# Stores on another queue, a bias on another engine, and a last block in halves: one encoder block on eight Trainium2 cores

## The chip, the cores and the metric

The kernel runs on the 8 cores of one Trainium2 chip. Each core takes 2 of the 16 sequences and runs the same program on its own data; the cores exchange nothing. The metric is the device time of the slowest core in microseconds.

## The reference

One encoder layer over x (16, 2048, 1024) in float32. Cut to what matters:

```python
a = rmsnorm(h, g_mix);  q, k, v, zu, zv = split(a @ w_in)
attn_o = windowed_gqa(q, k, v, sink)          # 8 heads, 2 kv heads, 128-blocks, window +-128, ALiBi
vv = layernorm(gelu(zv), ln_g, ln_b)
mixed = einsum('hts,bnshc->bnthc', w_s, vv) + b_s.T[None, None, :, :, None]   # 8 groups of 64 columns
sgu_o = gelu(zu) * mixed
h = h + concat(rmsnorm(attn_o), rmsnorm(sgu_o)) @ w_out
gate, val = split(rmsnorm(h, g_ffn) @ w_up)   # 2 x 2816 columns
h = h + (gelu(dwconv3(gate)) * val) @ w_down
h = h + (p @ w_ple_proj) * sigmoid(rmsnorm(h, g_ple) @ w_ple_gate)
return rmsnorm(h, g_final)
```

The bias b_s of the mixed gate has one number per group and position: within a 128-row block it is a column of 128 numbers for each of the 8 groups.

## The kernel before, in words

A core has 4096 rows, in 32 blocks of 128 (NBLK) and 16 pairs of blocks (NPAIR). There are two stages. The mixing stage computes h after the first residual, block by block, and stores it to a scratch tensor in DRAM (hmid). The feed-forward stage reads it back, in 16 windows (NW) of 256 rows.

The order of everything is written out by hand as a list of jobs. FIRST is the start, STEADY is one pair of blocks (repeated, with block numbers relative to the pair: `("SC", -1, 2)` is the third score product of the pair's first block minus one), LAST is the end of the stage, and `order()` puts the feed-forward windows behind. Each engine walks the one list and does its own part of each job, in order; an engine's instruction waits in place for semaphores, and everything behind it on that engine waits too. `banks_of` hands PSUM out in turn, two banks at a time.

Jobs of the mixing stage that matter here: KV, Q, SC (scores of one key block: matmul line 539, exponential on ScalarE line 688), MASK (the exponential times the ALiBi table, VectorE line 833), PV (probabilities times V, TensorE line 553), UVZ (the projections of the gating part, line 564, and GELU), LN_A and LN_B (its layer norm), MIX (the 128x128 position mixing, eight matmuls of line 574, then one matmul of line 578, which adds the bias as a product of a 128x128 tile with hi and lo parts of the bias and an indicator tile; VectorE line 874 multiplies the result from PSUM by the gate into sgo), NORM_SGU and NORM_ATT (ScalarE squares and sums, GpSimd takes the power and scales the rows into mrg), T (a DMA transpose of mrg, SyncE line 1151), OUT (line 598, and VectorE line 884 adds the product to x in place; this sets h_added), STORE_H (SyncE line 1158 stores the tile to hmid), LOAD_X (SyncE line 1117 loads block n+8 into the tile of block n, once its store has landed), STATS (ScalarE line 659 squares x of the next pair's blocks). GpSimd casts w_down and parts of w_up to bf16 in DRAM (CAST, lines 1058 and 1061), loads w_up for the next stage (LOAD_UP, line 1055), scales it (SCALE_UP, line 1066) and loads xT (LOAD_XT, line 1000).

In the STEADY list SyncE's part reads, for pair i: STORE_H(2i-4), T(2i-2), LOAD_X(2i+4), STORE_H(2i-3), T(2i-1), LOAD_X(2i+5).

In the feed-forward stage a window has 22 jobs U (gate and value matmuls, lines 615 and 619, the convolution's taps on ScalarE and VectorE, GELU), and then for each block DN (the down projection in two halves of 512 columns, line 628; VectorE line 927 adds it to the rows), NORM_P (ScalarE line 739 squares and sums the rows, GpSimd takes the power and writes the scaled rows as bf16 to db), TD (a DMA transpose of db to dT), G (gate product, line 637), P3 (embedding product, line 647; tanh of line 748 in place of the sigmoid; VectorE lines 933 and 936), SQ_OUT (line 752 squares for the final norm) and FINAL (VectorE line 942 and the store of the output).

## Time and profile before

| | us |
|---|---|
| median of 2 runs (1560.16, 1566.56) | 1563.36 |
| the profiled execution | 1555.21 |
| its span on the slowest core, core 7 | 1553.5 |
| its span on the quickest core, core 1 | 1537.0 |
| TensorE busy on core 7 | 1477.1 |
| VectorE, ScalarE, GpSimd busy | 901.5, 710.4, 455.8 |

The span runs from the first to the last instruction of a core. Busy time is the time in which an engine has an instruction in work; matmuls are pipelined, so that a busy TensorE is not one at its peak. The mixing stage lasts from 0 to about 500 us, the feed-forward stage from there to the end.

### The profile page before, as it was taken

The numbers are of one execution on the slowest core, as the hardware profiler recorded it, in microseconds if no ns is written. First come the engines' busy times: TensorE is split into PE (matmuls) and PEld (weight loads), VectorE is DVE, ScalarE is ACT, GpSimd is POOL, SyncE is SP. The second block draws the span as 40 slices with busy tenths as digits, with TensorE's granted clock in tenths as the row PEclk, the third lists the DMA queues.
The fourth block names the chain that finished last, engine by engine and source line by source line (L and its number), as shares of the span: only waits on it lengthen the run. The fifth ranks groups of instructions, "written<-read, shape, count | busy, mean of one in ns | idle before, by whom it ended". The sixth has DMA issues, their size and how long they took to land.

```text
span 1553.5 us, 32774 instructions; the slowest of 8 cores (1537.0 to 1553.5 us)
## 1 busy us (share of the span) xinstructions
PE 1477.1 (95%) x10920; PEld 980.3 (63%) x10920; DVE 901.5 (58%) x1740; ACT 710.4 (46%) x1303; POOL 455.8 (29%) x838
## 2 busy tenths in 40 slices
PE   4899899989989999999999999999999999999996
PEld 3545555555547677585766758577685866758572
DVE  2776666566757466474655647456473755647464
ACT  3655565657654244252543526244252533525242
POOL 5555687778651111010111101111010210100101
PEclk8999999999999999999999999999999999999999
DMA  9548999999569604222240422314132240311112
GB/s 192 95 85 188 176 186 177 197 178 195 116 160 289 122 15 100 45 68 62 59 106 15 100 62 56 88 29 106 29 85 62 59 105 15 99 35 52 33 47 68
DMA packets 143830, 153.70 MB, mean 99 GB/s; under 512 B 103808, under 2 KB 116256, under 8 KB 142848
## 3 DMA queue, kind: packets, MB, share of 16 engines
q1 hardware_dynamic: 125360, 112.49, 28.1%
q0 software_dynamic: 18304, 39.11, 15.9%
q8 instruction: 90, 1.47, 0.4%
q14 instruction: 76, 0.62, 0.1%
HBM read 127.77 MB, written 40.89 MB: 109 GB/s over the span
## 4 chain that ended last, share of the span: by engine, by line
PE 67%; DMA 9%; DVE 7%; issue 7%; POOL 5%; ACT 4%; DVEq 0%; SPq 0%; ACTq 0%; POOLq 0%
PE ps L628 20%; PE ps L619 16%; PE ps L615 15%; PE ps L637 7%; DMA x<-x 5%; DMA hmid<-x 4%; PE ps L564 3%; PE ps L598 3%; DVE t L906 2%; DVE hR L936 1%; DVE sg L933 1%; ACT sg L748 1%; DVE uT L921 1%; POOL upv L1066 1%; PE ps L647 1%
## 5 line engine op out<-in xcount | busy, mean ns | idle before, releaser
L615 PE MATMUL ps<-cT,upg 128*128 128x258 bf16 x2816 | 374.2, 274 | 2.6 <-DVE upv L788 2.6
L619 PE MATMUL ps<-cT,upv 128*128 128x256 bf16 x2816 | 364.8, 272 | 3.0 <-DVE uT L921 3.0
L628 PE MATMUL ps<-dn,uT 128*128 128x512 bf16 x1408 | 309.0, 379 | 0.0
L615 PEld LDWEIGHTS ps<-cT,upg 128*128 128x128 bf16 x2816 | 275.0, 98 | 46.3 <-issue 2.8
L619 PEld LDWEIGHTS ps<-cT,upv 128*128 128x128 bf16 x2816 | 273.0, 97 | 42.3 <-issue 6.6
L955 POOL TENSOR_SCALAR ss<-ss 128x1 f32<-128x1 f32 (+1 forms) x112 | 21.6, 193 | 936.5 <-ACT sg L752 395.5
L726 ACT ACTIVATE t<-ps,convp 128x256 f32<-128x256 f32 x352 | 196.3, 561 | 209.8 <-PE ps L615 201.0
L628 PEld LDWEIGHTS ps<-dn,uT 128*128 128x128 bf16 x1408 | 137.8, 98 | 162.7
L906 DVE SCALAR_TENSOR_TENSOR t<-ps,convp,t 128x256 f32<-128x256 f32 x352 | 169.6, 482 | 104.3 <-ACT t L726 103.2
L908 DVE SCALAR_TENSOR_TENSOR t<-ps,convp,t 128x256 f32<-128x256 f32 x352 | 170.3, 484 | 38.0 <-DVE t L906 1.4
L733 ACT ACTIVATE ge<-t 128x256 bf16<-128x256 f32 x352 | 144.1, 409 | 58.3 <-DVE t L908 55.3
L748 ACT ACTIVATE sg<-ps 128x1024 f32<-128x1024 f32 x32 | 32.8, 1024 | 280.4 <-PE ps L637 280.2
L921 DVE TENSOR_TENSOR uT<-ge,ps 128x256 bf16<-128x256 bf16 x352 | 144.7, 411 | 7.9 <-ACT ge L733 7.3
L927 DVE TENSOR_TENSOR hR<-ps,hR 128x1024 f32<-128x1024 f32 x32 | 39.2, 1225 | 147.6 <-PE ps L628 147.5
L598 PE MATMUL ps<-wout,mT 128*128 128x512 bf16 x512 | 119.1, 385 | 5.3 <-DMA mT<-mrg 2.1
L564 PE MATMUL ps<-wz,xT 128*128 128x512 bf16 x512 | 119.4, 392 | 2.2 <-ACT gvu L695 1.4
L637 PE MATMUL ps<-wg,dT 128*128 128x512 bf16 x512 | 115.7, 379 | 0.0
L688 ACT ACTIVATE E<-ps,rsx 128x1024 bf16<-128x1024 f32 x92 | 99.7, 1107 | 18.3 <-PE ps L539 15.8
L933 DVE SCALAR_TENSOR_TENSOR sg<-sg,ps 128x1024 f32<-128x1024 f32 x32 | 39.1, 1221 | 104.3 <-ACT sg L748 104.3
L564 PEld LDWEIGHTS ps<-wz,xT 128*128 128x128 bf16 x512 | 50.3, 101 | 67.7 <-issue 14.4
L598 PEld LDWEIGHTS ps<-wout,mT 128*128 128x128 bf16 x512 | 48.7, 99 | 65.2 <-issue 13.3
L833 DVE TENSOR_TENSOR E<-E,expb 128x1024 bf16<-128x1024 bf16 x92 | 67.0, 737 | 37.8 <-ACT E L688 37.5
(117 smaller groups left out, 1498.2 us busy)
## 6 DMA issues: line engine op xcount, KB each, us to landing
hmid<-x SPq DMA_DIRECT2D x32, 512.0 KB, 8.2
hA<-hmid SPq DMA_DIRECT2D x32, 512.0 KB, 5.7
hR<-hmid SPq DMA_DIRECT2D x32, 512.0 KB, 4.4
out<-hR SPq DMA_DIRECT2D x32, 512.0 KB, 2.9
x<-x SPq DMA_DIRECT2D x26, 512.0 KB, 7.5
xT<-xT POOLq DMA_DIRECT2D x12, 512.0 KB, 12.8
w_down<-w_down POOLq DMA_DIRECT2D x11, 512.0 KB, 7.0
upg<-w_up POOLq DMA_DIRECT2D x4, 1024.0 KB, 15.6
```

What stands on the lines that cost most here:

```text
L564: mm = pe.matmul(ps(b + half), xT[:, k, ts], wz[half][:, k, :], start=k == 0, stop=k == 7)
L598: mm = pe.matmul(ps(b + half), mT_r[n % 2][:, k, :], wout[:, k, half * 512:half * 512 + 512], start=k == 0, stop=k == 7)
L615: mm = pe.matmul(ps(b)[:, 0:PW + 2], up[gi, 0][:, k, o:o + 128], cT[:, k, LH - 1:LH + PW + 1], start=k == 0, stop=k == 7)
L619: mm = pe.matmul(ps(b + 1)[:, 0:PW], up[gi, 1][:, k, o:o + 128], cT[:, k, LH:LH + PW], start=k == 0, stop=k == 7)
L628: mm = pe.matmul(ps(b), uT[:, ci, ts], dn_row(ci)[:, half * 512:half * 512 + 512], start=ci == 0, stop=ci == NFC - 1)
L637: mm = pe.matmul(ps(b), dT_of(n)[:, k, :], wg[:, k, half * 512:half * 512 + 512], start=k == 0, stop=k == 7)
L688: act.activation(E_r[(k - 1) % 4], ps(bank[job], 2), AF.Exp, scale=rsx_r[(kb // 2) % 4][:, 2 + kb % 2:3 + kb % 2]).then_inc(exp_done)
L726: act.activation(t1_r[c % 2], ps(bank[job])[:, 1:PW + 1], AF.Identity, scale=convp[:, ci, 1:2], bias=convp[:, ci, 3:4]).then_inc(tap_mid)
L733: act.activation(ge_r[c % 2], t1_r[c % 2], AF.Gelu_apprx_tanh).then_inc(ge_done)
L906: dve.scalar_tensor_tensor(t1, pg[:, 0:PW], convp[:, ci, 0:1], t1, ALU.mult, ALU.add).then_inc(tap_left)
L908: dve.scalar_tensor_tensor(t1, pg[:, 2:PW + 2], convp[:, ci, 2:3], t1, ALU.mult, ALU.add).then_inc(tap_right)
L921: dve.tensor_tensor(uT[:, ci, :], ge_r[c % 2], ps(bank["U", w, ci] + 1)[:, 0:PW], ALU.mult).then_inc(u_done)
```

## The change

The one list of jobs becomes one list per engine; their order is that of before, but for what follows. STORE_H is done by ScalarE's DMA queue, at the places that its jobs had in the list (in LAST at places of its own). The bias matmul of MIX goes, with its two tiles, their clearing, loads and hi/lo split; VectorE now takes the eight groups one by one, (PSUM + bias column) x gate, with the bias as a per-row number. NORM_P no longer scales the rows: GpSimd casts them to bf16 as soon as they are added, and beside it the squares are summed (into the scratch tile sgj, which shares its bytes with sg, so ScalarE waits for the readers of sg) and half the reciprocal root is taken, which the tanh now takes as its per-row factor. The last window has a list of its own, LAST_BLOCKS: block 31 is added, cast, transposed (on TensorE, TURN_LAST, instead of by DMA), put through tanh, gated, squared, scaled and stored in halves of 512 columns, and its second DN half comes behind P3 of block 30.

```diff
-STEADY = [("STORE_H", -4), ("KV", 0), ("SC", -1, 0), ("SC", -1, 1), ("NORM_SGU", -2), ("STATS", 1), ("MIX", -2), ("LN_B", -1), ("MASK", -1, 0),
...
+STEADY = {
+    "PE": [("KV", 0), ("SC", -1, 0), ("SC", -1, 1), ("MIX", -2), ("Q", 0, 0), ("Q", 0, 1), ("MIX", -1), ("SC", -1, 2), ("OUT", -3), ("SC", 0, 0),
+            ("PV", -1), ("SC", 0, 1), ("SC", 0, 2), ("UVZ", 0), ("UVZ", 1), ("RB", 1), ("PV", 0), ("OUT", -2)],
+    "ACT": [("STORE_H", -4), ("KV", 0), ("SC", -1, 0), ("SC", -1, 1), ("NORM_SGU", -2), ("STATS", 1), ("SC", -1, 2), ("NORM_SGU", -1), ("SC", 0, 0),
+            ("STORE_H", -3), ("SC", 0, 1), ("NORM_ATT", -1), ("SC", 0, 2), ("UVZ", 0), ("UVZ", 1), ("NORM_ATT", 0)],
+    "DVE": [("KV", 0), ("MIX", -2), ("LN_B", -1), ("MASK", -1, 0), ("MASK", -1, 1), ("Q", 0, 1), ("MIX", -1), ("MASK", -1, 2), ("OUT", -3),
+            ("MASK", 0, 0), ("PV", -1), ("MASK", 0, 1), ("MASK", 0, 2), ("LN_A", 0), ("LN_B", 0), ("RB", 1), ("PV", 0), ("OUT", -2), ("LN_A", 1)],
+    "POOL": [("LOAD_UP",), ("NORM_SGU", -2), ("SCALE_UP",), ("STATS", 1), ("SCALE_UP",), ("SCALE_UP",), ("NORM_SGU", -1), ("SCALE_UP",),
+            ("SCALE_UP",), ("NORM_ATT", -1), ("SCALE_UP",), ("LN_A", 0), ("CAST",), ("LOAD_XT", 2), ("SCALE_UP",), ("NORM_ATT", 0), ("LN_A", 1),
+            ("SCALE_UP",)],
+    "SP": [("T", -2), ("LOAD_X", 4), ("T", -1), ("LOAD_X", 5)],
+}
...
+LAST_BLOCKS = [("TD", 28), ("NORM_P", 29), ("DN", 30, 0), ("TD", 29), ("DN", 30, 1), ("NORM_P", 30), ("G", 28, 0), ("G", 28, 1), ("P3", 28),
...
+               ("SQ_OUT", 28), ("TD", 30), ("G", 29, 0), ("G", 29, 1), ("P3", 29), ("SQ_OUT", 29), ("FINAL", 28), ("DN", 31, 0), ("ADD", 0),
+               ("G", 30, 0), ("G", 30, 1), ("P3", 30), ("TURN_LAST", 0), ("FINAL", 29), ("SQ_OUT", 30), ("DN", 31, 1), ("ADD", 1), ("FINAL", 30),
+               ("P3", 31), ("TURN_LAST", 1), ("G", 31, 0), ("G", 31, 1), ("GATED", 31), ("SQ_OUT", 31), ("FINAL", 31)]
...
+        elif j == ("TURN_LAST", 1):
+            at[j] = at["TURN_LAST", 0] + 1
+        elif j == ("P3", NBLK - 1):
+            at[j] = at["G", NBLK - 2, 0]
...
-    bs2x = after("bs2x", [128], BF16)
-    ind16 = after("ind", [512], BF16)
+    bsT = after("bsT", [8], F32)
...
+    last_f = at("last_f", X_OFF + 4096, [D], F32)
...
+    ffn = feeding(sum(j[0] == "U" for j in LAST["PE"]))
+    jobs = {e: mixing(e) + ffn for e in ("PE", "ACT", "DVE", "POOL", "SP")}
+    bank = banks_of(jobs["PE"])
...
-                        pe.matmul(ps(b)[:, cs], wsT[:, hh, :], nn[:, cs], start=hh == 0, stop=False, skip_group_check=True)
-                    q.wait_ge(ind_in, 16)
-                    q.wait_ge(bias_hi, 1)
-                    q.wait_ge(bslo_in, 16)
-                    pe.matmul(ps(b), bs2x, ind16, start=False, stop=True, skip_group_check=True).then_inc(mix_made)
+                        mm = pe.matmul(ps(b)[:, cs], wsT[:, hh, :], nn[:, cs], start=True, stop=True)
+                    mm.then_inc(mix_made)
...
-                    take(b, (r_added, n + 1))
+                    take(b, (r_added, n + 1 if n < NBLK - 1 else n + 1 + half))
...
+                    if n == NBLK - 1:
+                        q.wait_ge(last_turned, 2)
+                    elif n == NBLK - 3:
+                        q.wait_ge(dT_in[1], 16)
+                    else:
+                        q.wait_ge(dT_in[0], 16 * (n + 1 - (n > NBLK - 3)))
...
+                elif name == "TURN_LAST":
+                    half, b = job[1], bank[job]
+                    take(b, (last_turned, half + 1))
+                    q.wait_ge(db_done, NBLK + half)
+                    for c in range(4 * half, 4 * half + 4):
+                        mm = pe.transpose(ps(b).bitcast(BF16)[:, c * 128:(c + 1) * 128], db_x[:, c * 128:(c + 1) * 128], ident)
+                    mm.then_inc(last_made)
...
+                elif name == "STORE_H":
+                    n = job[1]
+                    q.wait_ge(h_added, n + 1)
+                    act.dma_start(h_d[n * 128:(n + 1) * 128, :], x_r[n % 8]).then_inc(h_stored[n % 8], 16)
...
-                    if 0 < n < NBLK - 1:
-                        q.wait_ge(dT_in[n - 1 == NBLK - 3], 16 if n - 1 == NBLK - 3 else 16 * n)
-                    act.activation(db_of(n), hR_r[n % 4], AF.Square, accum_out=ss[:, 2, n:n + 1]).then_inc(p_squared)
-                elif name == "P3":
+                    if n < 2:
+                        q.wait_ge(h_stored[7], 16 * (NBLK // 8))
+                    q.wait_ge(r_done, gated)
+                    q.wait_ge(p_squared, p_squares)
+                    q.wait_ge(o_squared, o_squares)
+                    act.activation(sgj, hR_r[n % 4], AF.Square, accum_out=ss[:, 2, n:n + 1]).then_inc(p_squared)
+                    p_squares += 1
+                elif name == "ADD":
+                    n, half = NBLK - 1, job[1]
+                    hs = slice(half * 512, half * 512 + 512)
+                    q.wait_ge(r_added, n + 1 + half)
+                    q.wait_ge(r_done, gated)
+                    q.wait_ge(p_squared, p_squares)
+                    q.wait_ge(o_squared, o_squares)
+                    act.activation(sgj[:, hs], hR_r[n % 4][:, hs], AF.Square, accum_out=ss[:, 2 + half, n:n + 1]).then_inc(p_squared)
+                    p_squares += 1
+                elif name == "TURN_LAST":
+                    half = job[1]
+                    q.wait_ge(last_made, half + 1)
+                    q.wait_ge(g_made, 2 * (NBLK - 3) + 2)
+                    act.activation(dT_x[:, 4 * half:4 * half + 4, :], ps(bank[job]).bitcast(BF16)[:, half * 512:half * 512 + 512].rearrange("p (c t) -> p c t", c=4),
+                                   AF.Copy).then_inc(last_turned)
+                elif name == "P3" and job[1] < NBLK - 1:
                     n = job[1]
                     q.wait_ge(g_made, 2 * n + 2)
-                    if n == 0:
-                        q.wait_ge(h_stored[7], 16 * (NBLK // 8))
+                    q.wait_ge(p_rstd, n + 1)
+                    q.wait_ge(r_done, n)
+                    q.wait_ge(p_squared, p_squares)
+                    q.wait_ge(o_squared, o_squares)
+                    act.activation(sg, ps(bank["G", n, 0], 2), AF.Tanh, scale=ss[:, 2, n:n + 1]).then_inc(tanh_done)
+                    gated += 1
+                elif name == "GATED":
+                    n = job[1]
+                    q.wait_ge(p_rstd, n + 1)
+                    q.wait_ge(r_done, n)
+                    q.wait_ge(p_squared, p_squares)
+                    q.wait_ge(o_squared, o_squares)
+                    for half in range(2):
+                        hs = slice(half * 512, half * 512 + 512)
+                        q.wait_ge(g_made, 2 * n + 1 + half)
+                        act.activation(sg[:, hs], ps(bank["G", n, 0] + half), AF.Tanh, scale=ss[:, 2, n:n + 1]).then_inc(tanh_done)
...
+                        for half in range(2):
+                            hs = slice(half * 512, half * 512 + 512)
+                            q.wait_ge(r_done, n + 1 + half)
+                            act.activation(sgj[:, hs], hR_r[n % 4][:, hs], AF.Square, accum_out=ss[:, 3 - half, n:n + 1]).then_inc(o_squared)
+                elif name == "FINAL" and job[1] == NBLK - 1:
+                    n = job[1]
+                    q.wait_ge(f_done, NBLK)
+                    q.wait_ge(o_rstd, n + 1)
+                    act.activation(last_f[:, 512:1024], last_f[:, 512:1024], AF.Copy, scale=o_r(n)).then_inc(last_scaled)
...
-                    dve.tensor_tensor(sgo, ps(bank[job]), gvu_r[n % 2][:, 512:1024], ALU.mult).then_inc(sgo_done)
+                    q.wait_ge(bsT_in, 16)
+                    for hh in range(8):
+                        cs = slice(hh * 64, (hh + 1) * 64)
+                        mul = dve.scalar_tensor_tensor(sgo[:, cs], ps(bank[job])[:, cs], bsT[:, hh:hh + 1],
+                                                       gvu_r[n % 2][:, 512 + hh * 64:576 + hh * 64], ALU.add, ALU.mult)
+                    mul.then_inc(sgo_done)
...
+                elif name == "ADD":
+                    n, half = NBLK - 1, job[1]
+                    hs = slice(half * 512, half * 512 + 512)
+                    q.wait_ge(dn_made, 2 * n + 1 + half)
+                    q.wait_ge(hR_in[n % 4], 16 * (n // 4 + 1))
+                    dve.tensor_tensor(hR_r[n % 4][:, hs], ps(bank["DN", n, 0] + half), hR_r[n % 4][:, hs], ALU.add).then_inc(r_added)
+                elif name == "GATED":
+                    n = job[1]
+                    hR = hR_r[n % 4]
+                    q.wait_ge(p3_made, n + 1)
+                    q.wait_ge(db_done, n + 2)
+                    for half in range(2):
+                        hs = slice(half * 512, half * 512 + 512)
+                        q.wait_ge(tanh_done, n + 1 + half)
+                        dve.scalar_tensor_tensor(sg[:, hs], sg[:, hs], 1.0, ps(bank["P3", n] + half), ALU.add, ALU.mult).then_inc(s_done)
+                        q.wait_ge(s_done, n + 1 + half)
+                        dve.scalar_tensor_tensor(hR[:, hs], sg[:, hs], 0.5, hR[:, hs], ALU.mult, ALU.add).then_inc(r_done)
+                    q.wait_ge(r_done, n + 2)
+                    dve.tensor_tensor(last_f, hR, gfin_bc, ALU.mult).then_inc(f_done)
...
+                elif name == "FINAL" and job[1] == NBLK - 1:
+                    q.wait_ge(f_done, NBLK)
+                    q.wait_ge(o_rstd, NBLK)
+                    dve.tensor_scalar(last_f[:, 0:512], last_f[:, 0:512], o_r(NBLK - 1), None, ALU.mult).then_inc(f_done)
...
-                    pool.memset(ind16, 0.0).then_inc(consts_set)
-                    pool.memset(bs2x, 0.0).then_inc(consts_set)
...
+                    q.wait_ge(r_added, n + 1)
+                    if 0 < n < NBLK - 1:
+                        q.wait_ge(dT_in[n - 1 == NBLK - 3], 16 if n - 1 == NBLK - 3 else 16 * n)
+                    pool.tensor_copy(db_of(n), hR_r[n % 4]).then_inc(db_done)
                     q.wait_ge(p_squared, n + 1)
-                    scaled_rows(db_of(n), hR_r[n % 4], ss[:, 2, n:n + 1], D, db_done)
+                    variance(ss[:, 2, n:n + 1], ss[:, 2, n:n + 1], D / 4, 4 * RMS_EPS)
+                    pool.tensor_tensor(ss[:, 2, n:n + 1], ss[:, 2, n:n + 1], nhalf[:, 0:1], ALU.pow).then_inc(p_rstd)
+                elif name == "ADD":
+                    n, half = NBLK - 1, job[1]
+                    hs = slice(half * 512, half * 512 + 512)
+                    q.wait_ge(r_added, n + 1 + half)
+                    pool.tensor_copy(db_x[:, hs], hR_r[n % 4][:, hs]).then_inc(db_done)
+                    if half == 1:
+                        q.wait_ge(p_squared, n + 2)
+                        pool.tensor_tensor(ss[:, 2, n:n + 1], ss[:, 2, n:n + 1], ss[:, 3, n:n + 1], ALU.add).then_inc(last_summed)
+                        q.wait_ge(last_summed, 1)
+                        variance(ss[:, 2, n:n + 1], ss[:, 2, n:n + 1], D / 4, 4 * RMS_EPS)
+                        pool.tensor_tensor(ss[:, 2, n:n + 1], ss[:, 2, n:n + 1], nhalf[:, 0:1], ALU.pow).then_inc(p_rstd)
...
-                elif name == "STORE_H":
-                    n = job[1]
-                    q.wait_ge(h_added, n + 1)
-                    sp.dma_start(h_d[n * 128:(n + 1) * 128, :], x_r[n % 8]).then_inc(h_stored[n % 8], 16)
...
+                elif name == "FINAL" and job[1] == NBLK - 1:
+                    n = job[1]
+                    q.wait_ge(f_done, n + 2)
+                    sp.dma_start(out_d[n * 128:(n + 1) * 128, 0:512], last_f[:, 0:512]).then_inc(out_stored[n % 4], 16)
+                    q.wait_ge(last_scaled, 1)
+                    sp.dma_start(out_d[n * 128:(n + 1) * 128, 512:1024], last_f[:, 512:1024]).then_inc(out_stored[n % 4], 16)
```

## Rows read from the trace of the kernel before

**Rows 1.** Spans and granted clock, the slowest core.

```profile
core 7: 1553.5 us, clock 0.985
```

**Rows 2.** Stages: stretch, length, busy per engine, granted clock, DMA share, GB/s.

```profile
160.00:240.00 80.00, 72.82 (x589) 41.15 (x588) 48.34 (x81) 47.37 (x68) 59.62 (x112) 0.96 0.99 181
...
320.00:400.00 80.00, 75.54 (x615) 42.84 (x612) 51.93 (x88) 50.04 (x73) 60.12 (x112) 0.96 0.94 188
...
600.00:700.00 100.00, 99.59 (x778) 75.40 (x776) 64.50 (x138) 48.32 (x103) 15.73 (x28) 1.00 0.27 64
...
1500.00:1554.00 54.00, 41.02 (x210) 20.16 (x208) 22.13 (x26) 14.95 (x25) 9.34 (x17) 0.93 0.18 55
```

**Rows 3.** Who waited for the x loads of line 1117 (us in total, times).

```profile
  ACT junk L659: 18.1, 4
```

**Rows 4.** Chain of waits: start us, us, what (a DMA to its landing).

```profile
142.84 7.01 PE ps L564 x32
...
302.39 11.17 DMA hmid<-x
...
313.62 12.41 DMA x<-x
...
331.71 8.48 PE ps L564 x32
```

**Rows 5.** Timeline of SyncE's queue, two pairs: start us, us, line.

```profile
310.26 1.22 SPq L1151 DMA_TRANSPOSE mT<-mrg  x1
...
313.62 0.33 SPq L1117 DMA_DIRECT2D x<-x  x1
...
338.86 1.22 SPq L1151 DMA_TRANSPOSE mT<-mrg  x1
...
340.18 0.51 SPq L1117 DMA_DIRECT2D x<-x  x1
```

**Rows 6.** Timeline of GpSimd, the first transfer of each of the two pairs.

```profile
312.10 0.62 POOL L1058 DMA_DIRECT2D w_down<-w_down  x1
...
341.86 0.62 POOL L1058 DMA_DIRECT2D w_down<-w_down  x1
```

**Rows 7.** Source L1117 in 340 to 341 us: the load issued at 340.18.

```profile
DMA to landing us min/median/max: 4.8/4.8/4.8
```

**Rows 8.** Timeline of VectorE in a pair without a stall.

```profile
293.56 0.68 DVE L874 TENSOR_TENSOR sgo<-ps,gvu 128x512 f32<-128x512 f32 x1
...
295.01 1.35 DVE L833 TENSOR_TENSOR E<-E,expb 128x1024 bf16<-128x1024 bf16 x2
...
296.58 1.23 DVE L826 TENSOR_TENSOR qT<-ps,rsb 128x1024 bf16<-128x1024 f32 x1 [0.22 <-PE ps L524]
...
298.21 0.69 DVE L874 TENSOR_TENSOR sgo<-ps,gvu 128x512 f32<-128x512 f32 x1 [0.41 <-POOL mrg L964]
...
299.56 0.69 DVE L833 TENSOR_TENSOR E<-E,expb 128x1024 bf16<-128x1024 bf16 x1 [0.66 <-ACT E L688]
```

**Rows 9.** Timeline of TensorE, same pair: PV(-1).

```profile
300.92 0.91 PE L553 MATMUL ps<-va,E 128*128 128x65 bf16 x24
```

**Rows 10.** Groups by form: xcount | busy us, mean ns | idle before.

```profile
L874 DVE TENSOR_TENSOR sgo<-ps,gvu 128x512 f32<-128x512 f32 x32 | 22.0, 686 | 12.0 <-POOL mrg L964 10.4 <-PE ps L578 1.6
...
L812 DVE TENSOR_SCALAR va<-ps,rsx 128x128 bf16<-128x128 f32 x32 | 9.7, 345 | 3.4 <-PE ps L503 3.4
...
L578 PE MATMUL ps<-ind,bs2x 128*128 128x512 bf16 x32 | 12.2, 380 | 0.0
```

**Rows 11.** Timelines of four engines at the end of the span.

```profile
1532.06 3.62 PE L637 MATMUL ps<-wg,dT 128*128 128x512 bf16 x16
...
1542.93 1.02 ACT L748 ACTIVATE sg<-ps 128x1024 f32<-128x1024 f32 x1
...
1548.56 0.55 POOL L1108 TENSOR_TENSOR ss<-ss,nhalf 128x1 f32<-128x1 f32 x1
...
1549.22 1.28 DVE L942 SCALAR_TENSOR_TENSOR hR<-hR,ss,gfin 128x1024 f32<-128x1024 f32 x1 [1.27 <-POOL ss L1108]
```

254 lines of the change are left out of this document (121 added, 133 removed), and 23 rows, old and new, of tables (FIRST, LAST).

## Prediction

> **What bounds the kernel now.** First the stage table. From 600 us on TensorE is busy 99.6 of every 100 us at the full granted clock, so nothing that only helps another engine pays there. In the mixing stage it is not full: 72.8 and 75.5 of 80 us at a clock of 0.96, and the last 54 us hold 41 busy ones [rows 2]. The span is 1553.5 us on the slowest core [rows 1]; the profiled execution took 1555.2 us, the median of the runs is 1563.4, so I make the sum on the profiled execution and lay the difference of 8.2 us on top.
>
> Next I asked who waits in the mixing stage. ScalarE's squares of x (line 659) waited four times for the x load, 18.1 us together [rows 3]. The chain shows what that is: store of h from 302.39, 11.17 us, then the x load from 313.62, 12.41 us; then the 32 gate/value matmuls (line 564) took 8.48 us where a pair without a stall took 7.01, because the granted clock had dropped behind the gap [rows 2, 4]. Block n+8 cannot be loaded before block n is stored, and only the odd blocks run short. A stall so costs its wait, less some 0.7 us of cover, and 1.5 us of slow matmuls: 4 x (4.5 - 0.7 + 1.5) = 21 us.
>
> Why 12.4 us for a load? Compare two pairs on SyncE's queue. In one the transpose is issued at 310.26 and the load only at 313.62, when the store has landed. In the next the transpose is at 338.86 and the load at 340.18, the minimum of 1.3 us behind it [rows 5]. GpSimd puts its w_down, w_up and xT transfers up at 312.10 and at 341.86 [rows 6]. The load that came behind them took 12.4 us, the one ahead of them 4.8 [rows 4, 7]. So it is a race of 1 to 2 us with a price of 7.
>
> **Stores on ScalarE's queue.** Removed from SyncE: 32 issues, and the wait for h_added ahead of each. SyncE was seldom held by these waits; what changes is the queue. Today a store stands behind the x load of the even block, issued 0.4 us before it, and the transpose stands behind the store. With a queue of its own it need not finish behind them. The load of the odd block goes out at the later of two times: transpose + 1.3 us (311.6 here, 0.5 us ahead of GpSimd's 312.10) and landing of the store. To win, the store from 302.39 must land by 311.6: 9.2 us in place of 11.17 [rows 4 to 6]. Bounds: nothing gained (the 16 DMA engines show a share of 0.94 to 0.99 in the stage [rows 2], so another order may only move the waiting) and all 21 us gained. I take 16, as the missing time is small against what it sets free, and as the load then has 5 us of margin.
> The Trainium skill (DMA: Bandwidth & Descriptors, "Issuing engines are not separate DMA queues") speaks against it: all queues share the same 16 engines, and issuing from several only saves issue time. By that alone the edit is worth nothing; it is rival one. The same page ("Queues, rings and completion order") says that each engine takes turns between its queues, packet by packet, which would give the store turns of its own. No row of before shows two hardware queues at work.
>
> On ScalarE each store adds an issue; SyncE's took 0.33 us [rows 5]. Two per pair of some 24 us; ScalarE is not the bound. The new wait for h_added blocks what is queued behind: the K copy and two exponentials behind the first store, the exponential of SC(0,1) behind the second. The second add has ended by 302.39 [rows 4]; SC(0,1)'s exponential writes a tile that PV(-1), 0.91 us from 300.92 [rows 9], still reads, so it starts at 301.9 at the earliest and loses some 0.5 us; its next user is PV(0), behind 7 us of matmuls of line 564. I cost it at 0; uncovered it is at most 0.5 us a pair.
>
> **Gating bias.** TensorE loses one 512-column matmul a block. It stands with 0.38 us [rows 10], but back to back 32 of them take 7.01 us [rows 4], so it occupies 0.22: -0.43 us a pair if TensorE were alone. VectorE does eight operations of 64 columns for one of 512 (686 ns). The nearest row is line 812, 128 columns from PSUM: 345 ns each, 9.7 us for 32 that come in twos, so 261 ns from one start to the next. From 686 and 345 ns a column costs 0.89 ns, so 64 fewer take 57 off: 288 ns each alone, 204 in a row [rows 10]. Eight cost 7 x 204 + 288 = 1.72 us, or 2.30 if nothing overlaps: +1.03 to +1.61 a block. I take 1.03, as they follow each other without a wait.
> The Trainium skill (VectorE: DVE Perf Modes, "The TRN2 errata") has 120 cycles plus one per column for a PSUM source, 192 ns for 64 columns; by that the eight take 1.53 us, close to the lower end.
> Now replay a pair without a stall [rows 8]. Gating product of block -2 at 293.56; the masks end at 296.36 and would end at 297.39; the q scaling goes from 297.39 to 298.6; the product of block -1, until now at 298.21, from 298.6 to 300.3; mask (-1,2) to 301.0. PV(-1) began at 300.92 [rows 9], 0.67 us behind its mask; where TensorE really waited for a mask the distance was 0.15. New start 301.15: +0.2 us. With +1.61 it is 302.35: +1.4. With nothing late, -0.4. So +0.2 in 11 pairs, 2.5 us (-5 to +16). What is late next is PV(-1), the first place where VectorE's order reaches TensorE. At the end of the stage the longer product of block 31 stands on the way to the last transposes and OUT: +1. The start of the stage loses waits of the same size as the matmuls it saves: 0. The two small tiles that are no longer cleared take 0.9 us from GpSimd, ahead of x loads that take over 20: 0.
>
> **Gate from unnormed rows.** The cast to bf16 starts with the add and no longer behind the square and the power; the factor comes in with the tanh. In the steady stage TensorE is full either way, its transposed rows were never late, and the new waits of ScalarE (its scratch is the tile that the gate uses) are for things done a block earlier: 0. If one were exposed, it would cost about 1 us a window, 15 in all; nothing in 99.6 of 100 us suggests it.
>
> **Last block.** Count from the end of G(30), 1532.06 + 3.47 = 1535.5. Before: to the end 18.0 us, and the second half of DN(31), 22 x 0.216 = 4.75, was done ahead of it: 22.75. Now: P3 0.86, four transposes 0.5, DN half 4.75 (6.1); add of a half 0.7 (6.9); cast of a half 0.7 (7.7); four transposes (8.3); copy 0.6 (9.0); G(31) 3.47 (12.5); tanh of a half 0.6, half of 1.02 and a fixed part (13.2); two half products 0.7 each (14.8); square of a half 0.8 (15.7); sum, variance, power 0.2 + 0.2 + 0.55 and hand-offs (17.1); scaling 0.6 (17.9); the store as before, 1553.5 - 1550.5 = 3.0 (20.9) [rows 1, 11]. Gain 1.9, say 2 (0 to 4). TensorE stands idle about 2 us ahead of G(31).
>
> **Sum:** -16 + 2.5 + 1 - 2 = -14.5 on the profiled execution: 1540.7. On the median: 1549.
>
> **Rivals.**
> One, the queue buys nothing: DMA engines near full set the pace. For it: a share up to 0.99. Against it: loads of the same size took 4.8 and 12.4 us by order alone. -1 for the stores, +3.5 bias, -2 end: 1564.
> Two, slower: the eight small operations cost their full 2.30 us, PV(-1) waits 1.4 us in each of 11 pairs (+16), first and last blocks +4, end -2; the longer pair gives the transfers time, so half of the gain on stalls stays at best and I count 8: 1563.4 + 18 - 8 = 1573. It turns slower than before once an operation costs over some 270 ns and the stalls do not vanish. Against it: line 812's twos overlap.
> Three, all covers hold: stalls gone (-21), the bias matmul saved (-5), +1, end -4: 1534.
> Four, ScalarE is held by its stores 0.5 us a pair: 1549 + 6 = 1555.
> That the change does not do what it says I find unlikely: the orders of TensorE, VectorE and SyncE in the mixing stage are unaltered but for the stores, and GpSimd's weight scalings move by a place or two.
>
> **Chances.** Forecast 0.52 (1541 to 1557), one 0.22, two 0.10, three 0.08, four 0.08. For 8 in 10: all of the forecast and four, most of one, half of three: 1535 to 1567. A measurement of this kernel tells about 2% from no change, 31 us here. Faster by more than that (under 1532) needs three and more, 0.07; slower (over 1594) needs two with stalls kept, 0.04; within, 0.89.
>
> **What would show it.** Line 659's waits for x fall from 18.1 us to under 5, with no odd x load over 8 us, and the store issued some 10 us ahead of it lands in under 9.2. VectorE's line with the eight operations takes 1.7 us a block. Matmuls of PV(-1) wait 0.1 to 0.3 us for the mask. TensorE stays at 99.6 from 600 us on. From the end of the last G to the end of the span: 8.4 us. I am wrong if the stores still take 10 us and more, or if TensorE gains gaps of over 1 us ahead of line 553 in every pair.

## The result and the profile after

The changed kernel took 1582.37 us (median), the kernel before 1568.73 us on the same chip: ratio 1.0115, 95% interval 1.0092 to 1.0139. It is slower by 1.15%, 18 us; 1549 was forecast, 1535 to 1567 as the range. The loss is under the 2% that the prediction calls distinguishable for one measurement of this kernel, but its interval is clear of no change. In some executions, of either kernel, the cores of a die run at a lower granted clock and the time is longer; they are in the two medians, but in no ratio, profile or mean of this document.

Spans of the profiled execution, first and slowest core and the two dies [rows 1 has before].

```profile
core 0: 1570.1 us, clock 0.982
...
core 3: 1573.3 us, clock 0.983
...
die 0 (median of its cores): 1564.4 us, clock 0.985
die 1 (median of its cores): 1563.8 us, clock 0.984
```

The stretches of [rows 2], after:

```profile
160.00:240.00 80.00, 70.48 (x558) 39.78 (x556) 51.90 (x123) 47.17 (x67) 60.28 (x110) 0.96 1.07 185
320.00:400.00 80.00, 72.29 (x590) 41.39 (x588) 54.50 (x125) 48.80 (x69) 59.98 (x108) 0.96 0.99 169
600.00:700.00 100.00, 99.29 (x726) 70.45 (x725) 58.27 (x115) 44.26 (x90) 14.91 (x28) 1.00 0.30 83
```

TensorE is busy 2 to 3 us less in each 80 us of the mixing stage, and from 600 us on 99.3 of 100, not 99.6. The share of the DMA engines is as high as it was or higher.

Waits between 130 and 430 us, core 3 (us in total, times, longest). To be seen: x is still late, as in [rows 3], and three waits are new or bigger, PV(-1) for its mask, ScalarE's K copy for the add of h (the store ahead of it waits for that), OUT for the transposed rows.

```profile
ACT junk L705 <- DMA x<-x: 22.6, 5, 6.1
PE ps L590 <- DVE E L917: 20.5, 9, 6.0
ACT kz L724 <- DVE x L973: 12.6, 10, 3.0
PE ps L632 <- DMA mT<-mrg: 6.8, 5, 3.9
```

The chain of waits, core 3, against [rows 4]:

```profile
170.05 13.43 DMA hmid<-x
183.54 12.42 DMA x<-x
201.65 8.35 PE ps L601 x32
...
248.70 14.36 DMA mT<-mrg
263.31 6.50 PE ps L632 x16
```

Store and load of an odd block take 25.9 us together here; the pair in [rows 4] took 23.6. The transposes of an even block now stand in the chain too, 14.36 us, and the OUT behind them takes 6.50 us for 16 matmuls: the granted clock was 0.55 in these 6.5 us, behind the gap, and 0.98 in the 15 us before.

VectorE in one pair, as in [rows 8], and the groups that answer to [rows 10]:

```profile
327.89 1.61 DVE L961 SCALAR_TENSOR_TENSOR sgo<-ps,bsT,gvu 128x64 f32<-128x64 f32 x8
...
333.10 1.63 DVE L961 SCALAR_TENSOR_TENSOR sgo<-ps,bsT,gvu 128x64 f32<-128x64 f32 x8 [0.60 <-POOL mrg L1076]
```

```profile
L961 DVE SCALAR_TENSOR_TENSOR sgo<-ps,bsT,gvu 128x64 f32<-128x64 f32 x256 | 51.9, 275 | 12.7 <-POOL mrg L1076 10.6 <-PE ps L611 2.1
...
L816 ACT ACTIVATE sg<-ps,ss 128x1024 f32<-128x1024 f32 x31 | 34.6, 1116 | 270.8 <-PE ps L675 270.7
```

The eight operations take 1.61 to 1.63 us (1.72 forecast). The tanh with a factor per row takes 1116 ns; with a constant it took 1024 before.

The end of the span, core 3, against [rows 11]:

```profile
1548.28 0.61 POOL L1220 CAST db<-hR 128x512 bf16<-128x512 f32 x1
...
1556.55 1.29 DVE L1054 SCALAR_TENSOR_TENSOR hR<-hR,ss,gfin 128x1024 f32<-128x1024 f32 x1
1556.74 1.57 POOL L1220 CAST db<-hR 128x512 bf16<-128x512 f32 x1 [0.30 <-DVE hR L1022]
...
1558.45 0.38 PE L682 MATMUL ps<-ident,db 128*128 128x128 bf16 x4 [1.78 <-POOL db L1220]
...
1559.68 5.15 PE L675 MATMUL ps<-wg,dT 128*128 128x512 bf16 x16 [0.84 <-ACT dT L807]
```

The same cast takes 0.61 us alone and 1.57 us beside VectorE's final scaling of block 30. TensorE so stands 1.78 and 0.84 us, and G(31) takes 5.15 us at a granted clock of 0.69, where the 16 matmuls of G(30) took 3.62.

**Where the 18 us are.** For every kernel run, this table has the mean over the 8 cores of one profiled execution: start of KV(4), from there to KV(15), to U(0,0), to U(15,0), to the end (first matmul of each), then per core the idle time of ScalarE ahead of the squares of x from KV(4) on, and the gaps ahead of OUT between KV(4) and KV(15).

```
                        KV(4) -KV(15) -U(0,0) -U(15,0)  -end  x late  OUT late
before                  128.3  283.0    43.8   1002.5   88.4    16.6      1.1
after                   129.5  293.1    47.2   1005.1   89.5    11.6     11.5
s1_stores_alone         127.7  285.0    43.5   1002.1   88.4     8.4     10.2
s2_bias_alone           127.9  279.0    47.1   1002.6   88.7     9.5      1.2
s3_stores_back          127.9  280.4    46.9   1004.2   89.3    10.0      0.8
s4_cast_later           126.3  286.8    43.2   1003.0   88.4     5.1     11.2
m1_even_stores          127.2  282.2    43.3   1002.4   88.4    13.4      1.2
m3_load_behind          126.5  277.4    43.9   1002.7   88.4     9.8      1.6
b1_no_bias              125.6  279.2    43.6   1002.3   88.4    14.1      3.1
c1_copy_late_before     126.5  268.0    43.8   1086.2   88.4     1.0      0.0
c4_copy_late_stores     127.1  272.2    43.3   1085.7   88.4     1.0      1.8
c3_copy_late_bias       129.3  274.9    46.6   1087.2   88.7     1.4      0.6
c2_copy_late_after      130.5  277.1    46.3   1087.0   89.3     1.0      1.9
g1_gate_const           128.5  293.1    47.1   1004.7   88.3    12.4     12.8
t2_dn_first             128.8  292.8    47.1   1005.9   88.6    10.2     13.4
b2_best                 126.3  277.6    43.3   1003.0   88.3    10.2      2.5
b3_last_block           126.7  276.1    43.7   1002.9   86.5     8.8      1.5
b4_copies_split         126.5  276.1    43.7   1029.9   86.5     8.8      1.7
```

After minus before: 1.2 + 10.1 + 3.4 + 2.6 + 1.1 = 18.4 us, the 18 us that the timing shows. The stretch repeats well where the mixing stage is the same code: 293.1, 293.1 and 292.8 us in three kernels with the changed stage, 276.1 to 277.6 in four with the order of m3. That of before itself was profiled once, and within one execution the cores lie far apart: 275 to 290 us before, 287 to 299 after. So a difference of 2 to 4 us in this column is not settled by it.

The whole span can be had with less noise, as every execution has it for every core. Mean over the 8 cores and all executions counted, with before on the same chip at the same time:

```
                  before    this   difference
s1_stores_alone   1541.6  1549.2     +7.6
s2_bias_alone     1541.6  1549.8     +8.2
s3_stores_back    1541.6  1553.0    +11.3
s4_cast_later     1541.6  1549.7     +8.1
m1_even_stores    1542.4  1542.6     +0.2
m3_load_behind    1542.4  1537.8     -4.6
b1_no_bias        1542.4  1542.0     -0.4
b2_best           1544.8  1539.2     -5.6
b3_last_block     1543.5  1536.3     -7.2
```

From one execution to the next such a mean varies by 1.4 to 3.5 us (standard deviation), over 8 to 24 executions. The one profiled execution of before has 1546.0, above all four means of before here, and those of s1, s2 and s3 lie 2.6 to 4.6 us below the means of theirs: the table of stretches shows these three edits too cheap. Stores alone (+7.6) and the other edits together (s3, +11.3) add up to 18.9 us, about the 18 of the whole change.

### The profile page after: what moved, and what is told of

The parts are those of the page before. It is cut to its first block, busy times and chain, and to the rows that moved or that the text cites. A ratio compares the mean times of both kernels' runs of the same rounds, so it can differ in the third digit from the quotient of the medians.

```text
span 1573.3 us, 33032 instructions; the slowest of 8 cores (1555.0 to 1573.3 us)
## 1 busy us (share of the span) xinstructions
PE 1478.4 (94%) x10896; PEld 980.4 (62%) x10896; DVE 925.9 (59%) x1965; ACT 718.2 (46%) x1311; POOL 455.1 (29%) x838
## 4 chain that ended last, share of the span: by engine, by line
PE 69%; DMA 10%; DVE 8%; issue 6%; ACT 4%; POOL 3%; DVEq 0%; ACTq 0%; POOLq 0%; SPq 0%
PE ps L662 19%; PE ps L653 16%; PE ps L649 15%; PE ps L675 7%; DMA x<-x 5%; PE ps L632 3%; DMA hmid<-x 3%; PE ps L601 3%; DMA mT<-mrg 2%; DVE t L995 1%; ACT E L734 1%; DVE sgo L961 1%; PE ps L692 1%; DVE hR L1044 1%; DVE sg L1041 1%
## 5 line engine op out<-in xcount | busy, mean ns | idle before, releaser
L1067 POOL TENSOR_SCALAR ss<-ss 128x1 f32<-128x1 f32 (+1 forms) x112 | 21.5, 192 | 906.8 <-ACT sg L835 405.6
L816 ACT ACTIVATE sg<-ps,ss 128x1024 f32<-128x1024 f32 x31 | 34.6, 1116 | 270.8 <-PE ps L675 270.7
L632 PE MATMUL ps<-wout,mT 128*128 128x512 bf16 x512 | 123.7, 395 | 11.8 <-DMA mT<-mrg 6.8
L675 PEld LDWEIGHTS ps<-wg,dT 128*128 128x128 bf16 x512 | 50.4, 99 | 62.3 <-issue 3.1
## 6 DMA issues: line engine op xcount, KB each, us to landing
upg<-w_up POOLq DMA_DIRECT2D x4, 1024.0 KB, 16.6
```

The lines of the kernel that those rows point to most:

```text
L632: mm = pe.matmul(ps(b + half), mT_r[n % 2][:, k, :], wout[:, k, half * 512:half * 512 + 512], start=k == 0, stop=k == 7)
L675: mm = pe.matmul(ps(b), dT_of(n)[:, k, :], wg[:, k, half * 512:half * 512 + 512], start=k == 0, stop=k == 7)
```

## The experiments

**One edit at a time.** s1 and s2 add one edit to the kernel before; s3 takes the stores out of the kernel after.

```diff
# s1: stores only (and their places near the end, as in the kernel after)
-                elif name == "STORE_H":   (SyncE)
-                    sp.dma_start(h_d[...], x_r[n % 8])
+                elif name == "STORE_H":   (ScalarE)
+                    act.dma_start(h_d[...], x_r[n % 8])
# s2: bias only
-                    pe.matmul(ps(b), bs2x, ind16, ...)
+                    for hh in range(8):
+                        mul = dve.scalar_tensor_tensor(sgo[:, cs], ps(bank[job])[:, cs], bsT[:, hh:hh + 1], ...)
```

> The kernel before with only the 32 stores of h moved to ScalarE's queue, at the places they have in the kernel after. The step from KV(4) to KV(15) grew by 9.9 us in the whole change (11 pairs, 0.9 us each). Queue theory (the store on its own queue delays the transposes of the merged rows and holds ScalarE's K copies until the add is done): this edit alone takes 8 to 10 us more than before, TensorE shows gaps of over 1 us ahead of OUT that end with the landing of mT. Bias theory (VectorE's longer order makes the whole loss): this edit alone is within 2 us of before. The forecast on record: 16 us less.

> The kernel before with only the gating bias moved: the 512-column matmul and its constants go, VectorE does eight operations of 64 columns instead of one of 512. Bias theory: mixing stage longer by 0.9 us a pair and by some 3 us at its end, so 12 to 15 us more than before. Queue theory: only the end of the stage and the first blocks show it, 3 to 5 us more. The forecast on record: 3.5 us more.

> The kernel after with only the stores put back on SyncE's queue at their old places (bias, gate and last block as changed). Queue theory: 8 to 10 us less than the kernel after, so some 5 to 9 us more than before. Bias theory: the same as the kernel after within 2 us.

Measured against before, on the slowest core: s1 1.0032 (0.9995 to 1.0069), s2 1.0026 (0.9988 to 1.0065), s3 1.0075 (1.0025 to 1.0126). The intervals of s1 and s2 include no change, but in the mean over the cores they stand 7.6 and 8.2 us above before, more than twice the spread of single executions. None alone makes the 1.15%, and neither theory of one cause holds: the stores cost some 8 us and so does the bias. What s1 did to the waits is plain. The chain of s1, core 0:

```profile
191.87 14.81 DMA mT<-mrg
206.68 0.25 issue
206.93 5.30 PE ps L598 x16
...
224.39 12.80 DMA hmid<-x
237.26 14.58 DMA x<-x
```

And the two queues of s1 in that time, SyncE's and ScalarE's:

```profile
220.66 1.24 SPq L1155 DMA_TRANSPOSE mT<-mrg  x1
223.07 0.33 SPq L1121 DMA_DIRECT2D x<-x  x1
```

```profile
224.39 0.33 ACTq L692 DMA_DIRECT2D hmid<-x  x1
```

The odd block's store goes out 3.7 us behind the even block's transposes and runs beside them. Medians over the 8 cores, before and s1: the odd store lands after 9.6 and 9.0 us, the even transposes after 11.3 and 12.5, the even x load after 9.0 and 11.1. The store won 0.6 us and the two transfers in flight paid 3.3. x is late by 8.4 us a core in place of 16.6, OUT by 10.2 in place of 1.1: the wait changed its place. OUT starts at least 0.24 us behind the landing of its rows. Before, the even transposes had 2.4 us to that start in the median, and in 19 of 88 pairs they had none to spare (under 0.3 us); in s1 that was so in 47 of 88.

**Which store does it.** m1 moves only the even blocks' stores.

```diff
+                elif name == "STORE_H" and job[1] % 2 == 0:   (ScalarE)
                 elif name == "STORE_H" and job[1] % 2 == 1:   (SyncE)
```

> The kernel before with only the stores of the even blocks on ScalarE's queue; those of the odd blocks stay on SyncE's, behind the even block's transposes. Sharing theory (a store on a queue of its own takes its turns from the transposes in flight beside it; only the odd blocks' stores, issued 12.5 us into the pair, meet the even transposes, 8.6 to 21 us): the even transposes take 11.3 us again in place of 12.5, the gaps ahead of OUT between KV(4) and KV(15) are some 1 us a core in place of 10.2, and this stretch takes 280 to 283 us. Rival (any store on ScalarE's queue costs, by the wait that ScalarE spends on it): gaps as with all stores moved, 285 us.

0.9974 (0.9936 to 1.0013), and +0.2 us in the mean over the cores, where all stores cost 7.6. The even transposes land after 10.4 us, OUT is late by 1.2 us, the stretch takes 282.2 us. The sharing theory holds in this: the harm comes from the store that meets the transposes. How the DMA engines share their time between the two is not shown.

**Is there a better order at all?** s4 moves GpSimd's copies behind the x load they race with (`CAST_AT = 31` to `39`). m3 moves a load:

```diff
-... ("MIX", -1), ("LOAD_X", 4), ("MASK", -1, 2) ... ("STORE_H", -3), ("SC", 0, 1)
+... ("MIX", -1), ("MASK", -1, 2) ... ("STORE_H", -3), ("LOAD_X", 4), ("SC", 0, 1)
```

> The kernel before with one constant changed: GpSimd puts up the two transfers that copy w_down and w_up as bf16 8 places later in its order, behind the norm of the attention rows of the pair's first block instead of ahead of the load of xT. Race theory (a load of x that goes out just behind these transfers takes 12 us, one ahead of them 5): the waits of ScalarE's squares for x fall below 10 us from 18 to 30, and the time falls by 5 to 15 us. Rival (the transfers only collide with something else, the transposes above all): same within 3 us, with new waits of OUT for mT.

> The kernel before with only the x load of the even block put behind the odd block's store in SyncE's order (it went out 0.5 us ahead of it). Order theory (a queue serves its transfers in turn, so the store stood behind the load): the odd stores land in 7 to 8 us in place of 9.6, the waits of ScalarE's squares for x fall from 16.6 us a core to under 9 without new gaps ahead of OUT, the stretch KV(4) to KV(15) falls from 283 to 275 to 278 us. Rival (the engines are full, whatever gains takes from another): the sum of x waits and gaps ahead of OUT stays within 3 us, time within 3 us.

s4: 1.0026 (0.9995 to 1.0057), +8.1 us in the mean. The race theory was right on x (16.6 to 5.1 us) and wrong on time, since OUT is now late by 11.2 us, as its rival had it: the even transposes land after 12.2 us for 11.3, the odd store after 11.6 for 9.6. m3: 0.9972 (0.9941 to 1.0003), -4.6 us in the mean, the stretch 277.4 us. The order theory holds, but its sizes were a little too good: x is late by 9.8 us (under 9 was expected), and the odd store lands after 8.3 us (7 to 8) for 9.6. The load ahead of the store is the only thing that moved. The even load (landing 22.4 us into the pair for 21.6) has time. This is what the stores' new queue was to bring, without a second queue.

**Volume.** c1, c2, c3 and c4 put all of the bf16 copies of w_down and w_up behind the stage, in before, in after, with the bias alone and with the stores alone.

```diff
-            if i >= 4 and m == CAST_AT:
-                put("CAST", i - 4)
...
+        *[("CAST", i) for i in range(11)], ("LOAD_UP", 5, 0), ("LOAD_UP", 5, 1),
```

> The kernel before with all of GpSimd's bf16 copies of w_down and w_up put behind the mixing stage, so the total time grows by the wait for them in the first window (30 to 80 us); what counts is the stretch KV(4) to KV(15). Volume theory (the transfers of the stage fill the DMA engines, and every wait for x or for the transposed rows comes from that): no waits for x and no gaps ahead of OUT, the stretch takes 264 to 267 us (11 pairs of 24.0 to 24.2), transposes and stores land 2 to 4 us sooner. Rival (latency of each queue's own order, not volume): waits of 8 us and more remain, over 272 us.

> The kernel after with all of GpSimd's bf16 copies of w_down and w_up put behind the mixing stage; what counts is the stretch KV(4) to KV(15), which took 293.1 us in the kernel after, 283.0 before and 268.0 before with the copies late. Volume theory (the stores on ScalarE's queue cost only because the DMA engines are full, so that they take from the transposes): the stretch takes 267 to 271 us, the gaps ahead of OUT fall from 11.5 to under 3 us a core. Rival (ScalarE's wait for the add costs by itself): 274 us and more, with PV or SC late.

> The kernel before with the bias on VectorE and the bf16 copies behind the mixing stage; the stretch KV(4) to KV(15) counts (268.0 us without the bias edit, 277.1 with all edits). VectorE theory: 274 to 277 us, PV(-1) waits 0.5 us a pair, mixing matmuls wait for the norm. ScalarE theory: 268 to 271 us (the floor of a pair rose by 0.1 to 0.2 us only, as the forecast had it). End of the stage 46 to 47 us in both.

> The kernel before with the stores on ScalarE's queue and the bf16 copies behind the mixing stage. ScalarE theory (a store stands in ScalarE's order behind the wait for its add, and the K copy, the exponentials and the banks that they free stand behind it): 273 to 276 us with the q matmuls waiting 0.4 us and more a pair for the K copy. VectorE theory: 268 to 270 us. If both stay under 271, only the two together cost, as the bias edit makes the add later by the 0.8 to 1.0 us for which ScalarE then stands.

In c1 the stretch falls from 283.0 to 268.0 us (264 to 267 were expected) and no pair takes over 26.5 us any more (23 of 88 did). The even transposes land after 8.2 us for 11.3, the odd store after 6.8 for 9.6. So the copies make the stalls, by their bytes or by the moment at which they come: these runs do not part the two. (In total the four took 1621 to 1638 us, one execution each, as the first window then waits for the copies.) With the stalls gone the price of each edit is bare: stores +4.2, bias +6.9, all together +9.1 us. The volume theory's 267 to 271 us for c2 missed; c3 came as the VectorE theory had it, and c4, 272.2, between its two theories. Waits of TensorE between 130 and 400 us, core 3 of c1:

```profile
PE ps L572 <- DVE x L882: 1.0, 3, 0.4
PE ps L522 <- DVE va L810: 1.0, 4, 0.3
PE ps L562 <- DVE x L882: 0.5, 1, 0.5
PE ps L572 <- DVE nn L866: 0.2, 1, 0.2
```

and of c2:

```profile
PE ps L589 <- DVE E L916: 5.0, 9, 0.6
PE ps L560 <- ACT kz L723: 3.6, 9, 0.7
PE ps L610 <- DVE x L972: 2.3, 8, 0.5
PE ps L610 <- DVE nn L951: 2.0, 7, 0.3
```

PV(-1) waits 0.56 us for its mask in nine of the eleven pairs, the q matmuls up to 0.7 us for the bank that ScalarE's K copy frees, the mixing matmuls for the norm and the add, each wait small and in nearly every pair. With the bias alone, core 3 of c3 has the same list but for the K copy:

```profile
PE ps L546 <- DVE E L814: 4.5, 9, 0.6
PE ps L567 <- DVE nn L849: 2.6, 9, 0.3
PE ps L517 <- DVE va L793: 2.5, 6, 0.5
```

Over the 8 cores, TensorE's gaps between KV(4) and KV(15) are 2.8 us a core in c1 and 12.8 in c3: ahead of PV for the mask 0 and 4.7, ahead of the mixing matmuls for the norm 0.2 and 2.6, ahead of the q matmuls for the V copy 0.9 and 2.6. In c4 they are 5.6 us: ahead of OUT for the transposed rows 0 (c1) and 1.8, ahead of the q matmuls for the K copy 0 and 1.5. So even there part of the stores' price is the transposes. In c4, 10 K copies stood 12.4 us behind the store's wait for the add (130 to 430 us, core 3):

```profile
ACT kz L676 <- DVE x L886: 12.4, 10, 5.2
```

**The bias on either engine.** b1 has no bias at all.

```diff
-                    pe.matmul(ps(b), bs2x, ind16, start=False, stop=True, ...)
```

> The kernel before without the gating bias at all (left out: the bias matmul, and no addition elsewhere; VectorE keeps its one product). It parts the two sides of the bias edit. VectorE theory: with eight operations TensorE gained nothing (floor of a pair 24.1 to 24.25 us against 24.0) because PV(-1) waited 0.56 us; without them a pair's floor is 23.6 us and the end of the stage takes 43.4 us, not 47.1, so the stage is 4 to 8 us shorter than before. Rival (the transfers set the pace and the end of the stage is TensorE's own order): stretch within 2 us of before, end of the stage 43.8.

1.0005 (0.9967 to 1.0044). The bias is left out here altogether, so the result is not the layer's. The tenth percentile of a pair from KV(5) on, a pair without a stall, is 23.61 us; before 24.04, s2 24.11. So the two matmuls cost TensorE 0.43 us a pair, as forecast, and the sixteen operations cost 0.50: 0.07 net (0.2 forecast). Yet b1 is no faster. In its one profile the stage is 6.7 us shorter, as the VectorE theory had it (4 to 8), but the mean span over its executions is only 0.4 us less. Its waits for late transfers are as long as before (x 14.1, OUT 3.1 us); that shorter pairs run into them is argued, not shown. The stage's end takes 43.6 us without the bias, 43.8 before, 47.1 in s2: the 3.3 us there are the eight operations alone. TensorE's waits there in the kernel after, 430 to 478 us, core 3 (before, core 7, the first four were 1.1, 0.7, 2.2 and 1.1 us, the last 0.7):

```profile
PE ps L632 <- DVE mT L968: 2.5, 1, 2.5
PE ps L611 <- DVE nn L952: 1.9, 1, 1.9
PE ps L620 <- POOL mrg L1076: 1.5, 1, 1.5
PE ps L632 <- DVE qT L910: 1.4, 1, 1.4
...
PE ps L576 <- DVE sgo L961: 1.3, 1, 1.3
```

**Gate and last block.**

```diff
# g1
-    act.activation(sg, ps(bank["G", n, 0], 2), AF.Tanh, scale=ss[:, 2, n:n + 1])
+    act.activation(sg, ps(bank["G", n, 0], 2), AF.Tanh, scale=0.5)
# t2: order of the last jobs
-("G", 30, *), ("P3", 30), ("TURN_LAST", 0), ..., ("DN", 31, 1), ("ADD", 1), ("FINAL", 30), ("P3", 31), ("TURN_LAST", 1), ("G", 31, *), ("GATED", 31)
+("DN", 31, 1), ("ADD", 1), ("FINAL", 29), ("G", 30, *), ("TURN_LAST", 0), ("TURN_LAST", 1), ("P3", 30), ("SQ_OUT", 30), ("P3", 31), ("G", 31, *), ("FINAL", 30), ("GATED", 31)
```

> The kernel after with a constant scale of 0.5 in the tanh of all blocks but the last (left out there: the root-mean-square factor of the gate); waits and orders are as they were. Scale theory (the tanh with a factor per row takes 1.12 us for 1.02 and holds ScalarE ahead of the window's second chunk): a window takes 66.95 us again in place of 67.10 and the gaps of TensorE ahead of the first gate matmuls of a chunk fall from 5.4 to 3.0 us in all. Rival (the new places of the cast, the square and their waits cost it): the window stays at 67.10.

> The kernel after with only the order of the last blocks changed: both halves of DN(31) and their adds ahead of G(30), both turns of the last rows between G(30) and the two P3, FINAL(30) behind G(31). Cover theory (TensorE stood idle 1.78 us ahead of the second turn and 0.84 ahead of G(31), since the cast of the second half took 1.57 us beside VectorE's FINAL(30), and G(31) then ran at the lower granted clock, 5.15 us for 3.47): no idle time over 0.2 us ahead of G(31), G(31) in 3.5 us, from U(15,0) to the end of the span 85.1 us in place of 89.4 (before: 88.4). Rival (the chain add, cast, turn, copy is longer than G(30) and the lower clock comes anyway): 88 us or more.

g1 leaves out the root-mean-square factor of the gate in all blocks but the last. A window takes 67.01 us in the median (before 66.95, after 67.10), so the tanh's factor makes 0.09 of 0.15 us; what makes the rest no run shows. Over all 15 windows g1 shows only 0.4 of the 2.6 us, as its first window took 66.3 us for 65.5 after. t2: TensorE's last matmul ends 3.1 us sooner, but the end only 0.9, 88.6 us (85.1 was expected). G(31) took 3.62 us, at the full granted clock, and still the cover theory missed: behind G(31) VectorE and ScalarE were still at work for block 30, and P3(31) waited 1.24 us for the tanh of block 30.

**A version that beats both.** b2 is before with m3's order and t2's last block (gate from unnormed rows in block 31 alone), written with one list per engine. b3 moves P3(31) between the halves of G(31) and block 30's square and scaling behind the last tanh and products. b4 puts 3 of the 11 copies of w_down behind the stage.

> The kernel before with two changes that the runs point to: the even block's x load behind the odd block's store in SyncE's order (stage 5.6 us shorter in the profile, time 0.28% less), and the last block in column halves in the order of t2_dn_first, with the gate from unnormed rows in the last block alone (3.3 us less if TensorE stays busy up to the last G). Bias by matmul, stores on SyncE's queue. Both together: 6 to 9 us less than before, ratio 0.994 to 0.996. If the gain in the stage was chance: 3 us less, 0.998.

> b2_best with only the last block's order changed: P3(31) between the halves of G(31) in place of ahead of it, the square of block 30 behind the last tanh, the final scaling of block 30 behind the last products. In b2_best the last block gained nothing (88.34 us from U(15,0) to the end, 88.39 before): P3(31) waited 1.16 us for the tanh of block 30, ScalarE's square of block 30 held the last tanh and VectorE's scaling of block 30 (1.29 us) held the last product. Theory (these three set the end): G(31) starts 1.8 us sooner, the last product 3 us sooner, 84.4 to 85.5 us from U(15,0) to the end, ratio to before 0.992 to 0.994. Rival (the second store of block 30 becomes the end): 87 us or more.

> b3_last_block with the last three of the eleven copies of w_down put behind the mixing stage, so three pairs of the stage carry less. Volume theory: these three pairs lose their waits, 2 to 4 us less to the first U, and the first window hides the copies: ratio to before 0.990 to 0.993. Rival: the first window waits for w_down at its first down matmuls, window 0 longer than 70 us, and the gain is gone.

b2: 1548.02 us, 0.9952 (0.9924 to 0.998). The ratio fell where it was expected, in part by luck: its last block took 88.3 us and gave nothing of the 3.3 us counted on, so the gain is that of m3's order. b3: 1546.76 us, 0.9946 (0.9924 to 0.9968), the last block 86.5 us, 1.9 less than before; 84.4 to 85.5 and a ratio of 0.992 to 0.994 were expected, both missed. VectorE's last scaling of block 30 and GpSimd's sum, core 2 of b3:

```profile
1538.77 1.28 DVE L1066 SCALAR_TENSOR_TENSOR hR<-hR,ss,gfin 128x1024 f32<-128x1024 f32 x1
1539.06 1.03 POOL L1079 TENSOR_SCALAR ss<-ss 128x1 f32<-128x1 f32 x1 [0.16 <-POOL ss L1244]
```

An operation on one column took 1.03 us beside it, 0.19 elsewhere. b4: 1.0149 (1.0108 to 1.0191), the first window waited some 27 us for w_down, and the stretch up to the first U did not shrink; its rival held. Both gains are under 1% and clear of their intervals.

## Why the prediction was wrong

**Stores: -16 forecast; +7.6 us alone in the mean span, +4.2 in the stretch with the stalls out of the way.** This is the step that failed, and the largest term of the sum. The store did win: with the whole change it lands after 8.8 us in the median (9.6 before), under the 9.2 that the step asked for. Two links behind that broke. First, the store's gain did not win the race. In the kernel after the transposes ahead of the odd load go out 21.5 us into the pair for 20.9, so the load goes out at 24.0 (22.7 before) and the copies at 23.0 (22.6): the load came behind the copies in 37 of 80 pairs, before in 39 of 79. The price of the race was read rightly: a load ahead of the copies took 4.9 us in the median, one behind them 10.6 (before) and 11.4 (after). Second, the bounds, nothing and all 21 us, excluded a loss, though the share of 0.94 to 0.99 [rows 2] was read. The step never asked what was in flight beside the store: the transposes, whose OUT has little slack. x is late by 11.6 us a core for 16.6, and OUT by 11.5 for 1.1: of the waits that were to vanish, 5 us went and 10.4 came. The forecast's 21 us were the stalls of the slowest core; on the mean of the cores c1, without any of the copies, gained 15.0. On top of the other edits the stores cost 6 us by the timings (1.0115 less 1.0075) and 12.7 in the stretch by two single profiles (after against s3); between these their size in company stays open.

The Trainium skill (DMA: Bandwidth & Descriptors, "Issuing engines are not separate DMA queues") says that all issuing engines end on the same 16 engines. By it rival one stood at nothing gained; the runs agree in that no time was won (s1 1.0032) and go further: which transfer pays changes. The Trainium skill's other rule (same page, "Queues, rings and completion order"), engines taking turns between queues, fits what the transposes lost: 12.5 us beside a store from another queue, where it stood behind them in theirs 11.3 before and 10.4 in m1.

**ScalarE held: 0 forecast, at most 0.5 us a pair.** c4 lost 4.2 us in 11 pairs, 0.38 a pair, of which TensorE's waits for the K copy are 1.5 us, 0.14 a pair, and its waits for transposed rows 1.8. So the bound held, and the value taken, 0, did not. The prediction named the K copy as held behind the store, but costed only the exponential; the K copy frees a bank for the q matmuls, and with the bias edit beside it (c2) they wait for it 3.5 us, 0.32 a pair.

**Bias: +0.2 a pair forecast.** The floor of a pair rose from 24.04 to 24.11 us, and the eight operations took 1.61 to 1.63 us (1.72 forecast): for one pair without a stall the replay was right. This step failed where it took that pair for all: with the copies out of the way it is 0.63 a pair (c3, 6.9 us in 11). PV(-1) waits for its mask in 72 of 88 pairs, 0.43 us a pair in the mean, and is not "the first place where VectorE's order reaches TensorE": ahead of it the mixing matmuls wait for the norm and the q matmuls for the V copy, 4.0 us together more than in c1, a term that the sum lacked. Rival two had PV(-1) late in every pair, but at 1.4 us and by operations of 2.30. In its one profile s2 has a shorter stretch than before, 279.0 for 283.0, with less waiting for x (9.5 for 16.6); as s2 takes 8.2 us more in the mean of eleven executions, of which the stage's end explains 3.3, a gain there is not shown. **End of the stage:** +1 forecast, +3.3 measured; the forecast counted block 31's product alone, but those ahead of it in VectorE's order stand ahead of the norm, the q scaling and the last copy as well, whose waits there are all longer than before.

**Gate: 0 forecast, +2.6.** The tanh grew by 92 ns, and with a constant in its place a window is 0.09 us shorter; the other 0.06 of the 0.15 us stays open. Busy 99.6% meant no cover left, not no cost.

**Last block: -2 forecast, +1.1.** The terms behind G(31) held: its last matmul to the end takes 8.5 us (8.4 forecast). Ahead of it, the cast of a half was put at 0.7 and took 1.57, and the 2 us in which TensorE was said to stand idle (2.6) also cost 1.5 us of clock in G(31) (5.15 for 3.62), a term that the sum put at nothing.
The Trainium skill (SBUF — State Buffer, "Who interferes with whom") says that a VectorE instruction with two SBUF inputs contends with a GpSimd one that reads SBUF. The trace agrees: 0.61 against 1.57 us.

**Rivals.** Rival two, slower than before, was nearest in the time (1573 for 1582) and had the sign, but its cause, eight operations of 2.30 us, is not what the trace shows. Rival one (the queue buys nothing) was nearer in cause, and its -1 for the stores was still too good.

## What to carry to other kernels

At a DMA share of 0.94 and more, a transfer made faster here made others slower: list what is in flight beside it and its slack, and put a loss in the bounds. Reordering pays only where the loser has slack, as the even x load of m3 had. A DMA whose issue waits for data belongs on an engine with nothing urgent behind it, and an edit that trades 0.2 us of TensorE for 0.9 of VectorE has to be replayed in every pair, at every place where TensorE takes something from VectorE, and at the stage's end. And one profile is one execution: where cores differ by 15 us within it, take the spans of all executions before a difference of a few us is believed.

## What the runs showed of the hardware

A two-input f32 operation of VectorE and GpSimd work in the same time: 0.61 to 1.57 us for the cast of a half, 0.19 to 1.03 us for an operation on a single column. A gap of 0.84 us after one of 1.78 let the granted clock of G(31) drop to 0.69, 5.15 for 3.62 us; a gap of 0.24 us ahead of the same matmuls in b3 did not (1.89 us a half), nor did one of 1.24 us ahead of P3(31) in t2 (G(31) 3.62 us). Eight 64-column operations from PSUM in a row take 1.61 us, 275 ns each and 192 ns from start to start in the median, the figure that stands in the prediction. A tanh of 128x1024 from PSUM takes 1024 ns with a constant scale and 1116 ns with a factor per row.
